# Three segments of 4, 6 and 6 k tiles for the input projection, in place of two halves of 8

### What is the reference?

```python
# x (1, 256, 2048), c (1, 2048), all f32; w_in has 5376 columns, d_ff = 8192
mod = c @ w_ada[0] + b_ada[0]                       # 6 x 2048
sh1, sc1, gt1, sh2, sc2, gt2 = jnp.split(mod, 6, axis=-1)
h = modulate(rmsnorm(x, g_mix[0]), sh1, sc1)        # h * (1 + sc1) + sh1
proj = h @ w_in[0]
qa, ka, va, qr, kr, vr, gr = jnp.split(proj, cuts, axis=-1)
ya = sliding_window_attention(qa, ka, va, sinks[0]) * beta_attn[0]   # heads split
yr = silu(gr) * head_group_norm(retention(qr, kr, vr), g_ret[0])
x = x + gt1[:, None, :] * (jnp.concatenate([ya, yr], axis=-1) @ w_out[0])
h2 = modulate(rmsnorm(x, g_ffn[0]), sh2, sc2)
x = x + gt2[:, None, :] * (jnp.square(jax.nn.relu(h2 @ w1[0])) @ w2[0])
return rmsnorm(x, g_final)
```

### What does the change do?

The input projection's k tiles are cut into three segments of 4, 6 and 6. The first 16 tiles of `w_ada` carry shift and scale for 4 k tiles (1024 columns, half a slot), and 32 further tiles carry 6 k tiles each (1536 columns). Weight groups are 4 k tiles in the first segment and mostly 3 (1536 columns instead of 2048) in the other two, so that the projection has 54 groups instead of 42. Two of the column blocks skip a segment border (`GR_JOBS[1]` over k tiles 0 to 9, `VR_JOBS[1]` over 0 to 3 and 4 to 15). More parts are kept and added: VectorE's additions go from 10 to 20. The gate is laid out by column block. The row sums of the second shift stay on TensorE. The core of the diff, with re-indexing left out:

```diff
-HALF = KT // 2
...
-JOBS = w_in_jobs(0, []) + w_in_jobs(HALF, [("tok", VR0 + TOK_COLS, 0, KT)])
+SEGMENTS = [(0, 4), (4, 6), (10, 6)]
+CHUNKS = [(0, 2), (2, 2), (4, 3), (7, 3), (10, 3), (13, 3)]
+CHUNKS_BEFORE = [sum(k < k0 for k, _ in CHUNKS) for k0, _ in SEGMENTS] + [len(CHUNKS)]
+KV_JOB = ("feat", KV0)
+Q_JOBS = [("wide", Q0 + TOK_COLS * n) for n in range(2)]
+QK_JOBS = [("wide", QR0 + TOK_COLS * n) for n in range(4)]
+GR_JOBS = [("tok", GR0 + TOK_COLS * n) for n in range(2)]
+VR_JOBS = [("tok", VR0 + TOK_COLS * n) for n in range(2)]
...
+JOBS = over([KV_JOB] + Q_JOBS + QK_JOBS + GR_JOBS[:1] + VR_JOBS, *SEGMENTS[0])
+J_A = len(JOBS)
+JOBS += over([KV_JOB], *SEGMENTS[1]) + over(GR_JOBS[1:], 0, 10) + over(Q_JOBS + QK_JOBS + GR_JOBS[:1] + VR_JOBS[:1], *SEGMENTS[1])
+J_B = len(JOBS)
+JOBS += over([KV_JOB] + Q_JOBS, *SEGMENTS[2]) + over(VR_JOBS[1:], 4, 12) + over(QK_JOBS + GR_JOBS + VR_JOBS[:1], *SEGMENTS[2])
...
+PIECES = {4: (4,), 6: (3, 3), 8: (4, 4), 10: (3, 3, 2, 2), 12: (3, 3, 3, 3)}
...
+SEG_START = [0, G_A, G_B]
+SUM_AFTER = [None, G_A - 4, G_B - 5]
...
 def tiles_before(g):
 
-    return KT + min(KT, (7 * g + 6) // 8) + min(2 * KT, max(0, (g - SUM_FROM) * 8 // 9))
+    middle = max(0, (g - G_B + 4) * 6 // 7)
+    return KT + min(KT, (16 * g + 6) // 7) + min(KT, max(0, g - G_A + 1)) + min(2 * KT, middle)
...
-                if what == "tile" and n < 2 * KT:
-                    k, c0 = n % KT, n // KT * (D // 2)
-                    src = w_ada[0, k * P:(k + 1) * P, :].rearrange("p (v n) -> p v n", v=6)[:, 0:2, c0:c0 + D // 2]
+                if what == "tile" and n < 3 * KT:
+                    k, (k0, nk) = n % KT, SEGMENTS[n // KT]
+                    src = w_ada[0, k * P:(k + 1) * P, :].rearrange("p (v n) -> p v n", v=6)[:, 0:2, k0 * P:(k0 + nk) * P]
...
-                    if g - 2 in LAST_GROUP[:J_B]:
-                        keep_half(LAST_GROUP.index(g - 2))
+                    if g - 2 in LAST_GROUP and FIRST_PART[LAST_GROUP.index(g - 2)]:
+                        keep_part(LAST_GROUP.index(g - 2))
...
-                    if g == G_B:
-                        modulate_second()
-                        modulated_head(1)
+                    if g - 2 in SUM_AFTER:
+                        modulate(SUM_AFTER.index(g - 2))
+                    if g - 3 in SUM_AFTER:
+                        modulated_head(SUM_AFTER.index(g - 3))
...
-                    if g == 0:
-                        pe.wait_ge(act_ready, 2)
-                    if g == G_B:
-                        pe.wait_ge(act_ready, 4)
+                    if g in SEG_START:
+                        pe.wait_ge(act_ready, CHUNKS_BEFORE[SEG_START.index(g) + 1])
...
-                    if g == G_B - 2:
-                        pe.wait_ge(lo_ready, ITEM_OF_TILE[2 * KT - 1] + 1)
-                        sum_mod(1, 2, 0)
+                    if g in SUM_AFTER:
+                        seg = SUM_AFTER.index(g)
+                        pe.wait_ge(lo_ready, ITEM_OF_TILE[(seg + 1) * KT - 1] + 1)
+                        sum_mod(ACC_OF[seg], 4 - 2 * seg, 0, 2 * SEGMENTS[seg][1])
...
-                nc.vector.scalar_tensor_tensor(out=acc[:, a, :], in0=stage[:, item % SLOTS, :], scalar=vec_T[:, V_C + k:V_C + k + 1],
-                                               in1=acc[:, a, :], op0=ALU.mult, op1=ALU.add).then_inc(lo_ready, 1)
+                nc.vector.scalar_tensor_tensor(out=acc[:, a, 0:cols], in0=stage[:, item % SLOTS, 0:cols], scalar=vec_T[:, V_C + k:V_C + k + 1],
+                                               in1=acc[:, a, 0:cols], op0=ALU.mult, op1=ALU.add).then_inc(lo_ready, 1)
...
             for n in range(KT):
                 sum_tile(n)
-                if n == 6:
+                if n == 7:
                     dve.wait_ge(squares, 2)
...
-                if n == 9:
+                if n == 12:
                     dve.wait_ge(sinks_loaded, 16)
```

More of the change, by code:

```diff
@@ L41 @@
 GR0 = VR0 + D - ATTN
-HALF = KT // 2
[L49 to L55, removed]
-JOBS = w_in_jobs(0, []) + w_in_jobs(HALF, [("tok", VR0 + TOK_COLS, 0, KT)])
-JOBS += [("out_attn", TOK_COLS * n, 0, HALF) for n in range(STRIPS)]
@@ L60 @@
-JOBS += [("out_ret", TOK_COLS * n, HALF, HALF) for n in range(STRIPS)]
-J_B = len(w_in_jobs(0, []))
-J_BQ, J_BGR = J_B + 1, J_B + 8
[L63 to L68, removed]
+SEGMENTS = [(0, 4), (4, 6), (10, 6)]
+CHUNKS = [(0, 2), (2, 2), (4, 3), (7, 3), (10, 3), (13, 3)]
@@ new lines, with over @@
+CHUNKS_BEFORE = [sum(k < k0 for k, _ in CHUNKS) for k0, _ in SEGMENTS] + [len(CHUNKS)]
[4 more added lines that the diff above has]
+VR_JOBS = [("tok", VR0 + TOK_COLS * n) for n in range(2)]
+def over(jobs, k0, nk):
+    return [(kind, c0, k0, nk) for kind, c0 in jobs]
+JOBS = over([KV_JOB] + Q_JOBS + QK_JOBS + GR_JOBS[:1] + VR_JOBS, *SEGMENTS[0])
@@ new lines @@
+J_A = len(JOBS)
+JOBS += over([KV_JOB], *SEGMENTS[1]) + over(GR_JOBS[1:], 0, 10) + over(Q_JOBS + QK_JOBS + GR_JOBS[:1] + VR_JOBS[:1], *SEGMENTS[1])
+J_B = len(JOBS)
+JOBS += over([KV_JOB] + Q_JOBS, *SEGMENTS[2]) + over(VR_JOBS[1:], 4, 12) + over(QK_JOBS + GR_JOBS + VR_JOBS[:1], *SEGMENTS[2])
+J_BQ, J_BGR = J_B + 1, J_B + 8
+J_OA = len(JOBS)
+JOBS += [("out_attn", TOK_COLS * n, 0, KT // 2) for n in range(STRIPS)]
+J_OR = len(JOBS)
+JOBS += [("out_ret", TOK_COLS * n, KT // 2, KT // 2) for n in range(STRIPS)]
@@ L69, with pieces @@
+J_MLP = len(JOBS)
+PIECES = {4: (4,), 6: (3, 3), 8: (4, 4), 10: (3, 3, 2, 2), 12: (3, 3, 3, 3)}
+def pieces(j):
+    kind, _, k0, nk = JOBS[j]
+    sizes = (nk,) if kind == "feat" else PIECES[nk]
+    return [(k0 + sum(sizes[:q]), n) for q, n in enumerate(sizes)]
+N_GROUPS = [len(pieces(j)) for j in range(J_MLP)]
+FIRST = [sum(N_GROUPS[:j]) for j in range(J_MLP + 1)]
 LAST_GROUP = [f - 1 for f in FIRST[1:]]
-G_B, G_OA = FIRST[J_B], FIRST[J_OA]
+FIRST_PART = [j < J_OA and JOBS[j][2] == 0 for j in range(J_MLP)]
@@ L71 @@
+G_A, G_B, G_OA = FIRST[J_A], FIRST[J_B], FIRST[J_OA]
+SEG_START = [0, G_A, G_B]
+SUM_AFTER = [None, G_A - 4, G_B - 5]
 SUPER = FF // D
@@ L80 @@
 MOD_UNITS = [(GT1, 1), (SC2, 0), (GT2, 1)]
-ACC_OF = (0, 1, 1, 0)
-SUM_FROM = 18
-PRE = 5 * KT
+ACC_OF = (0, 1, 0, 1, 0)
+BIASES = (32, 32, 64, 48, 80)
+GT1_TILE, SC2_TILE = 3 * KT, 4 * KT
+PRE = 6 * KT
 def values_group(b):
@@ L143, in build @@
         xn2 = sb("xn2", [P, TT, D], F32, y_at + 16384)
-        gate = sb("gate", [P, TT, D - ATTN], F32, y_at)
+        gate = sb("gate", [P, 2, TT, TOK_COLS], F32, y_at)
         qk_ret = sb("qk_ret", [P, 2 * PAIRS, T], F32, y_at + 16384)
@@ L243, in group_source, with group_width, tile_width @@
         def group_source(j, q):
[L245 to L249, removed]
+            kind, c0, _, _ = JOBS[j]
+            k, n = pieces(j)[q]
+            w = w_out_v if j >= J_OA else w_in_v
+            return w[:, k:k + n, c0:c0 + (FEAT_COLS if kind == "feat" else TOK_COLS)]
+        def group_width(g):
+            j = max(j for j in range(J_MLP) if FIRST[j] <= g)
+            return pieces(j)[g - FIRST[j]][1] * (FEAT_COLS if JOBS[j][0] == "feat" else TOK_COLS)
+        def tile_width(n):
+            return 2 * SEGMENTS[n // KT][1] * P if n < 3 * KT else D
         def banks(j):
@@ L278, in result_of @@
                 return v_ret[:, (c0 - VR0) // TOK_COLS, :, :]
-            return gate[:, :, c0 - GR0:c0 - GR0 + TOK_COLS]
+            return gate[:, (c0 - GR0) // TOK_COLS, :, :]
         def pair_at(g, step):
@@ L293, in load_group @@
                     sp.wait_ge(lo_ready, read)
-                sp.dma_start(stage[:, slot, :].rearrange("p (k n) -> p k n", k=src.shape[1]), src).then_inc(stage_full[slot], 16)
+                dst = stage[:, slot, 0:src.shape[1] * src.shape[2]].rearrange("p (k n) -> p k n", k=src.shape[1])
+                sp.dma_start(dst, src).then_inc(stage_full[slot], 16)
             sources = [group_source(j, q) for j in range(J_MLP) for q in range(N_GROUPS[j])]
             for i, (what, n) in enumerate(ITEMS):
-                if what == "tile" and n < 2 * KT:
-                    k, c0 = n % KT, n // KT * (D // 2)
-                    src = w_ada[0, k * P:(k + 1) * P, :].rearrange("p (v n) -> p v n", v=6)[:, 0:2, c0:c0 + D // 2]
+                if what == "tile" and n < 3 * KT:
+                    k, (k0, nk) = n % KT, SEGMENTS[n // KT]
+                    src = w_ada[0, k * P:(k + 1) * P, :].rearrange("p (v n) -> p v n", v=6)[:, 0:2, k0 * P:(k0 + nk) * P]
                 elif what == "tile" or what == "row":
-                    k, c0 = n % KT, MOD_UNITS[n // KT - 2][0] if what == "tile" else SH2
+                    k, c0 = n % KT, MOD_UNITS[n // KT - 3][0] if what == "tile" else SH2
                     src = w_ada[0, k * P:(k + 1) * P, c0:c0 + D].rearrange("p (a n) -> p a n", a=1)
@@ L386, in zero, with start_segment @@
                 pool.wait_ge(acc_zeroed, zeroed)
-            for a in range(2):
+            def start_segment(s):
+                a, (k0, nk) = ACC_OF[s], SEGMENTS[s]
                 zero(a)
```

(125 more changed lines are left out.)

28 lines of the change are left out of this document (11 added, 17 removed).

### What does the profiler show before the change?

The page is one execution under the profiler, slowest core; times in us unless marked ns, Lnnn a source line. Parts: engine busy times, 40 slices in busy tenths (PEclk is TensorE's granted clock), DMA queues, the critical chain, the costliest instruction groups (busy, mean ns, idle before and its releaser), DMA issues.

```text
span 1201.5 us, 15612 instructions
## 1 busy us (share of the span) xinstructions
PE 1130.3 (94%) x6235; PEld 964.5 (80%) x6235; DVE 808.2 (67%) x653; ACT 490.6 (41%) x495; POOL 19.1 (2%) x23
## 2 busy tenths in 40 slices
PE   0589999999999998999999999999999999999996
PEld 0589989888778777888888888888888888888884
DVE  5877768988876976875565556655555655565675
ACT  2233454555453434443433344333434333444442
POOL 2000001000000000100000000000000000000000
PEclk9789989999999998999999999999999999999998
DMA  9999988899997966666666657666666666665541
GB/s 367 401 331 333 359 287 308 317 362 385 358 407 277 314 211 210 204 213 237 247 218 199 186 182 272 216 238 184 198 190 245 230 231 188 185 199 178 189 158 70
DMA packets 152250, 302.94 MB, mean 252 GB/s; under 512 B 5088, under 2 KB 73296, under 8 KB 143632
## 3 DMA queue, kind: packets, MB, share of 16 engines
q1 hardware_dynamic: 150880, 298.08, 71.0%
q10 hardware_dynamic: 832, 2.93, 0.6%
q0 software_dynamic: 496, 1.35, 0.3%
HBM read 300.24 MB, written 2.10 MB: 252 GB/s over the span
## 4 chain that ended last, share of the span: by engine, by line
PE 88%; DVE 7%; DMA 3%; issue 1%; ACT 1%; ACTq 0%; DVEq 0%; SPq 0%
PE ps_job L765 19%; PE ps_job L800 14%; PE ps_job L801 14%; PE ps_job L802 14%; PE ps_job L768 9%; PE ps_job L780 4%; PE ps_job L781 4%; PE ps_job L782 4%; DVE acc L1044 3%; DVE w_lo L1104 1%; PE ps L864 1%; PE ps L742 1%; DMA stage<-in_w_ada 1%; DMA gate_rows<-in_w_ada 1%; DMA cst<-in_consts 1%
## 5 line engine op out<-in xcount | busy, mean ns | idle before, releaser
L1104 DVE TENSOR_TENSOR w_lo<-stage,w_hi 128x2048 fp32r<-128x2048 f32 x186 | 426.2, 2292 | 249.7 <-ACT w_hi L453 249.6
L453 ACT ACTIVATE w_hi<-stage 128x2048 fp32r<-128x2048 f32 x186 | 356.1, 1915 | 518.3 <-PE ps_job L802 316.0
L765 PE MATMUL ps_job<-act_hl,w_hi 128*128 128x512 f32 x1024 | 322.6, 396 | 1.3 <-DVE w_lo L1104 1.3
L768 PEld LDWEIGHTS ps_job<-act_hl,w_lo 128*128 128x128 f32 x1024 | 192.5, 188 | 45.5
L768 PE MATMUL ps_job<-act_hl,w_lo 128*128 128x256 f32 x1024 | 201.2, 278 | 0.0
L800 PE MATMUL ps_job<-w_hi,hid_hl 128*128 128x512 f32 x512 | 200.8, 392 | 0.0
L801 PE MATMUL ps_job<-w_lo,hid_hl 128*128 128x512 f32 x512 | 199.3, 389 | 0.0
L802 PE MATMUL ps_job<-w_hi,hid_hl 128*128 128x512 f32 x512 | 199.3, 389 | 0.0
L765 PEld LDWEIGHTS ps_job<-act_hl,w_hi 128*128 128x128 f32 x1024 | 156.3, 189 | 2.3 <-DVE w_lo L1104 1.3
L1044 DVE SCALAR_TENSOR_TENSOR acc<-stage,small,acc 128x2048 f32<-128x2048 f32 x64 | 150.3, 2349 | 5.9 <-DMA stage<-in_w_ada 2.8
L800 PEld LDWEIGHTS ps_job<-w_hi,hid_hl 128*128 128x128 f32 x512 | 96.1, 188 | 20.8 <-issue 1.0
(11 more groups left out here) (170 smaller groups left out, 789.4 us busy)
## 6 DMA issues: line engine op xcount, KB each, us to landing
stage<-in_w SPq DMA_DIRECT2D x128, 1024.0 KB, 5.4
stage<-in_w_ada SPq DMA_DIRECT2D x80, 1024.0 KB, 7.6
stage<-in_w_in SPq DMA_DIRECT2D x42, 1024.0 KB, 6.0
stage<-in_w_out SPq DMA_DIRECT2D x16, 1024.0 KB, 8.5
gate_rows<-in_w_ada SPq DMA_DIRECT2D x16, 1024.0 KB, 7.1
x_sb<-in_x ACTq DMA_DIRECT2D x1, 2048.0 KB, 14.2
out_y<-f_acc SPq DMA_DIRECT2D x3, 512.0 KB, 4.2
acc<-in_g_final POOLq DMA_DIRECT2D x1, 1024.0 KB, 12.7
```

The source lines that it names most:

```text
L453: nc.scalar.activation(w_hi[:, ring, :], stage[:, slot, :], ACT.Copy).then_inc(hi_ready, 1)
L765: nc.tensor.matmul(ps_job[:, 2 * pair + e, :], w_hi[:, ring, ws], act_hl[:, kt, :], start=(kt == 0), stop=False)
L768: last = nc.tensor.matmul(ps_job[:, 2 * pair + e, T:2 * T], w_lo[:, ring, ws], act_hl[:, kt, 0:T], start=False, stop=(kt == KT - 1))
L1104: nc.vector.tensor_tensor(w_lo[:, ring, :], stage[:, slot, :], w_hi[:, ring, :].bitcast(F32), ALU.subtract).then_inc(lo_ready, 1)
```

### How fast was the old version?

| | before |
|---|---|
| device time, median of 3 (range) | 1203.78 us (1203.51 to 1204.4) |
| profiled execution: its time, its span | 1203.31 us, 1201.5 us |
| PE busy | 1130.3 us (94%) |
| DVE busy | 808.2 us (67%) |
| ACT busy | 490.6 us (41%) |
| mean granted TensorE clock | 0.979 |
| DMA | 302.94 MB, mean 252 GB/s |

### What was expected?

After the first matmul it took TensorE as always busy, VectorE at 70 to 85%, transfers near their limit. A start 23 us earlier, less 7 and 6 us, gave 10 us: 1194 us expected, between 1185 and 1203 us.

### Did it help?

The kernel needs nearly the same time, 0.29% less.

Twenty runs of each kernel: 1203.23 us before (1201.59 to 1204.4), 1199.65 us after (1196.81 to 1202.34), medians. The ratio is 0.9971, 95% interval 0.9964 to 0.9979: 3.6 us faster, where 10 us were forecast. The profiled execution of after took 1201.98 us and so belongs to the long ones of its range; its span is 1.3 us shorter than that of before (1200.2 against 1201.5). From 420 to 480 us its mean granted clock is 0.86 against 0.91 in the trace of before, which costs it about 3 us there (0.05 of 60 us).

A forecast was written before the change was run, and what follows sets the result against it.

The forecast's parts named there:

- the start: Ahead of the first projection matmul: smaller first tiles and halved TensorE sums bring it to about 44 us, 23 us earlier.
- the first segment, 7 us: Ahead of group 7: VectorE's 16 tiles and seven splits, some 44 us, against 37 us of matmuls, lose about 7 us.
- hardly anything: Second segment: a tile, a split and half an added evacuation make 4.1 us beside a 4.26 us group; hardly any loss.
- the third segment, 6 us by transfers: Third segment: two groups with their attention pair need 14.2 us of transfers at 385 GB/s, TensorE about 13.5; 6 us lost.
- Nothing else on TensorE changes: Rest of TensorE's work: claimed unchanged, with the MLP keeping its length, so no further cost was set down.
- the other outcome: All segments: moved sums hold TensorE back, clock falls, lead lost, ten added evacuations cost 12 us; about 1209 us, slower 0.11.

### Why was the prediction right in its direction and too large?

Here the lead is how much earlier than before TensorE reaches the same work. A tile is 128 rows of `w_ada`, which VectorE sums; a split is VectorE's making of the low part of a weight group. Weight groups are counted from 0: the second segment begins at group 10, the third at group 31, and the output projection follows group 53.

**Right: the start.** The smaller first tiles and the halved column sum were to bring the first matmul to 44 us, 23 us earlier. It came at 42.5 us, 24.7 us earlier. With the later loads of `w_ada` cut to 512 columns and the later tile sums to 256 in both kernels, nearly all of it reached the end: 1174.8 against 1198.8 us.

**The main cause of the small gain.** The lead was spent ahead of the output projection: 24.7 us at the first matmul, 4.3 us there, 3.6 us in the medians. The work taken from ahead of the start (8.4 MB of loads, 17 us of tile sums) was moved into stages where VectorE and the transfers both lay close to their limits. Cutting the later loads and sums in both kernels raised the difference from 3.6 to 24.0 us. Of the 20.4 us lost, 18.4 went when both were cut, and 2.0 did not. About 2 us of the 18.4 are half-clock stretches that also came without any wait, when only the second segment's tiles were cut, so that VectorE and the transfers are shown to have taken some 16 to 18 us.

**The step that failed: the first segment, 7 us.** The prediction set VectorE's 44 us (the second segment's 16 tiles and seven splits) against 37 us of matmuls, took the difference as the loss, and left the transfers out of this segment. With only the loads cut, VectorE ran from 42.5 to 88.6 us without a gap, and the segment lost 6.3 us (it takes 11.0 us beyond its matmuls, against 4.7 with both cut). With only the sums cut it lost 7.1 us to the transfers (11.8 less 4.7), and in the real kernel, where tiles and weights share six staging slots and VectorE frees them, 10.6 us (15.3 less 4.7). Each of the three may hold 2.1 us of clock: with the loads and sums of these 16 tiles alone cut, TensorE had no wait and the segment still took 6.8 us beyond its matmuls. Against that run the losses are 4.2, 5.0 and 8.5 us. The sum that was missed: 16 tiles of 0.79 MB and seven weight groups come to some 20 MB. Three tiles and one group had landed at the first matmul; the other 16.5 MB take about 42 us at 395 GB/s, 5 us more than the matmuls.

**Missed: the second segment, "hardly anything".** From group 16 to 26 nothing is lost, with a tile of 1.82 us and a split of 1.75 us beside 4.3 us of matmuls. But from group 27 on the next tiles are whole slots again (2.35 us), and VectorE's timeline in after has no gap here:

```profile
205.06 2.35 DVE L1082 SCALAR_TENSOR_TENSOR acc<-stage,small,acc 128x2048 f32<-128x2048 f32 x1
207.32 1.75 DVE L1142 TENSOR_TENSOR w_lo<-stage,w_hi 128x1536 fp32r<-128x1536 f32 x1
208.99 1.22 DVE L1315 TENSOR_TENSOR v_ret<-ps_job,v_ret 128x1024 f32<-128x1024 f32 x1
210.13 2.34 DVE L1082 SCALAR_TENSOR_TENSOR acc<-stage,small,acc 128x2048 f32<-128x2048 f32 x1
```

From one tile to the next it takes 4.1 us without an addition and 5.1 us with one, 4.6 us on average from 200.94 to 214.66 us, beside a group of 4.1 to 4.3 us. That cost 4.5 us up to group 40, 2.1 of them ahead of the third segment, and all of it went when the sums were cut. The prediction had priced a tile, a split and half an addition for the narrow tiles, 4.1 us; with the tiles behind them the same sum is 4.7 us.

For an f32 addition of two tensors the Trainium skill (VectorE: DVE Perf Modes, The TRN2 errata) has (N + 151) / 0.96 ns, which makes an estimate of 1757 ns for 1536 columns. The split, a subtraction of that shape, agrees with a mean of 1754 ns.

**Right in size by luck: the third segment, 6 us by transfers.** It lost 5.7 us, but 2.4 of them to VectorE's tiles and splits, up to group 40, which the prediction left out there. The transfers took 3.3 us, and only in the last token groups, 320 to 360 us; in the pairs with wide groups they kept up at 411 GB/s, where the prediction had used 385.

**Not priced: the second column sum.** "Nothing else on TensorE changes" does not hold: two sums of 24 one-column matmuls (2.57 us each) stand in the projection where one of 32 (4.06 us) stood, which is 1.1 us more. The stretches at half clock behind them cost about as much in both traces: the granted clock of after is 0.91 from 80 to 100 and from 180 to 200 us, that of before 0.86 and 0.97 from 160 to 180 and from 180 to 200 us, some 3.5 us in either. With the lead otherwise kept, all such costs together came to 2.0 us, in a trace whose clock did not fall behind the first of the two sums.

So the expected 23 - 7 - 6 = 10 us became 24.7 - 10.6 - 2.1 - 5.7 - 2.0 = 4.3 us at the output projection. The time, 1199.65 us, lies inside the forecast 1185 to 1203 us only because that range reached almost to the time of before; the move of 3.6 us is little more than a third of the forecast one. The 1209 us given for the other outcome do not follow from its own terms: 12 us on top of 1203.8 us, with the lead lost, are 1216 us.

### What carries over to other kernels?

Work that is moved from ahead of the start into a steady stage is free only if each resource of that stage has room for it; sum every one of them over that stretch, loads and sums apart, and where two come out close to the same length, the loss can be more than the longer of them costs alone, as here (6.3 and 7.1 us alone, 10.6 us together). A busy share of 70 to 85% over a whole phase says little about the next 40 us: the moved tiles fell into a stretch where VectorE then ran at 96 and 87% and, with the later loads cut, without a gap. Cutting the loads and the sums apart and together, and together in the kernel before as well, is a quick way to see which of two limits takes a lead.

### What did the runs show of the hardware?

Transfers on this one core held 401 to 411 GB/s from 280 to 360 us, with a mix of 1 MB tiles and 0.79 MB weight groups; the prediction had taken the 385 GB/s of the kernel before in the attention stage for the limit. The Trainium skill (DMA: Bandwidth & Descriptors, Where 436 GB/s comes from) puts a ceiling of 435 GB/s on the ports into the on-chip memory; 411 is 94% of it, which agrees.

The clock fell without an idle TensorE ahead of it. After the column sum of one-column matmuls, which follows on a group of matmuls without a gap, the chain of after shows 512-column matmuls at 0.43 us, which is half clock (1.2 GHz), and then at 0.23 (2.4 GHz):

```profile
91.03 2.57 PE ps L780 x24
...
96.61 0.43 PE ps_job L840
...
98.28 0.24 PE ps_job L839
```

Such falls differ from run to run: with the later loads or sums cut, the granted clock is 1.00 from 80 to 100 us, in the stretch of the same column sum, and with only the second segment's tiles cut it is 0.91. Over the runs of after the mean granted clock lies between 0.981 and 0.987, and the time between 1196.81 us (0.987) and 1202.34 us (0.982).
